# Gated stage: half of the second head pair's block scores ahead of the samples' statistic, and the latents' low halves on GpSimd in place of VectorE

## The chip, the cores and the metric

The kernel runs on one core of a Trainium2 chip. The metric is the device time of one launch in microseconds (us), as the median of three runs. The core has five engines with their own instruction queues that meet through semaphores: TensorE (PE; its weight loads are listed apart as PEld), VectorE (DVE), ScalarE (ACT), GpSimd (POOL) and SyncE (SP). Each engine works through its queue in order.

## What is computed

The reference is one inference step of a two-layer streaming encoder over 512 prompt tokens and 8 sample sequences of 16 tokens (640 columns in all). Each layer is a feed-forward half step, a token mixer and a second feed-forward half step. The change lies in the mixer alone, where a gated linear attention (GLA, 4 heads) and a latent attention (MLA, 8 heads) share one input projection:

```
def gla_block(q, k, v, logg, s0):
    b = jnp.cumsum(logg, axis=2)
    ...
    att = jnp.einsum('bhtk,bhsk,bhtsk->bhts', q, k, decay)
    o = jnp.einsum('bhts,bhsv->bhtv', att, v) + jnp.einsum('bhtk,bhkv->bhtv', q * jnp.exp(b), s0)
    s1 = jnp.exp(b_last[:, :, 0, :])[..., None] * s0 + jnp.einsum('bhsk,bhsv->bhkv', k * jnp.exp(b_last - b), v)

o = rmsnorm(o, norm_g) * jax.nn.silu(gog.reshape(B, L, GLA_HEADS, GLA_DV))
q = (rmsnorm(cq, qnorm_g) @ w_uq).reshape(B, L, MLA_HEADS, MLA_NOPE + MLA_ROPE)
ckv = rmsnorm(ckv_raw, kvnorm_g)
```

## The kernel before

Activations lie with features on the 128 partitions and the 640 tokens along the columns. Most products are made in three passes from a rounded high half (`_hi`) and the rest, the low half (`_lo`): high by high, high by low, low by high (`mm3`, lines 1099 to 1103). ScalarE makes the high halves by a cast, another engine the low halves by a subtraction `lo = t - hi`. For most weight tiles of the mixer (`w_lo`) that is GpSimd, in the loop at line 531 over units of 128 x 1024, one per weight tile; each waits for ScalarE's cast of its unit (`whi_done`).

The order on every engine is written out by hand. Per layer the gated stage has two head pairs, j = 0 and 1, and 8 prompt blocks of 64 tokens (`NCH`) beside the samples.

On TensorE (`mix_pe`) the calls from line 1499 on set the order. `gla_att(j)` makes the scores of the 8 blocks, 4 small matmuls per block (line 1391), and then the scores of the samples (line 1395); `gla_keys(j)` transposes the decayed keys; `gla_states(j)` makes the blocks' state additions (line 1426); `gla_sample_states(j)` those of the samples (line 1442); `gla_out(j)` the outputs; `gla_stats(j)` the sums of squared outputs over three spans of columns (`OSPAN`), one matmul each (line 1496). The third span is the samples'. For the first pair, each of the three waits for DVE to be done with the PSUM bank that it writes: the third waits for the first of the two additions that DVE's `sample_states(0)` makes (line 2269), since bank 3 holds what is added there.

On DVE (`mix_dve`) the order from line 2302 on is: scores of pair 0 masked, decays of pair 1, block states carried, latents normalised (line 2312), `decays_out(1)` (q_sub, k_sub and k_dec of the second pair, lines 2194 to 2210), `sample_states(0)` (lines 2264 and 2269), `block_queries(1)` (lines 2185 and 2186), `gla_finish(0)` (outputs scaled, lines 2276 and 2281), `gla_scores(1)` (second pair's scores masked, lines 2225 to 2235), then the low halves of the five latent tiles (line 2327: three of the query latent `qn_lo`, two of the key and value latent `c_lo`, 128 x 640 each), then `gla_carry(1)` (lines 2250 and 2252), which waits for the second pair's block states.

On ScalarE (`mix_act`) the casts of the three query latent tiles to `qn_hi` (line 910) stand ahead of the first pair's output statistics (lines 930 and 934). Then four DMA issues (lines 940 to 943) wait for the scores of the samples of pair 1, and behind them come the casts to `c_hi` (line 916), the copy of the block keys `kd_t` for the second pair (lines 883 and 884), for which `gla_states(1)` on TensorE waits, and the casts of two weight units.

The low halves of the latents are read by the query projections (`qn_lo`) and the key and value projections (`c_lo`), behind the gated stage; they wait for them through the signal `clo`.

## Time and profile before

| what | us |
|---|---|
| timed runs: median (lowest to highest) of 3 | 2605.49 (2604.93 to 2606.4) |
| profiled execution, its own time | 2603.59 |
| its span, first to last instruction | 2601.6 |
| TensorE busy | 2513.9 (97%) |
| DVE busy | 1523.7 (59%) |
| ScalarE busy | 1074.4 (41%) |
| GpSimd busy | 385.2 (15%) |
| gated stage of layer 0, from the first scores to the query projections | 634.71 to 687.34 |

A row of the timeline gives the start of a group of instructions of one line and the stretch from the first one's start to the last one's end, then engine, line, operation, tiles written and read, shapes and how many; in brackets stands how long the engine was idle before it and what ended that. Of each fp32 matmul of the scores the trace has two records. The duration of an instruction that has begun and stands still for another engine includes the standing. The granted clock (PEclk) is 1.00 at 2.4 GHz and 0.50 at 1.2 GHz.

### The profile page before, as it was taken

The numbers are of one execution on the slowest core, as the hardware profiler recorded it, in microseconds if no ns is written. First come the engines' busy times: TensorE is split into PE (matmuls) and PEld (weight loads), VectorE is DVE, ScalarE is ACT, GpSimd is POOL, SyncE is SP. The second block draws the span as 40 slices with busy tenths as digits, with TensorE's granted clock in tenths as the row PEclk, the third lists the DMA queues.
The fourth block names the chain that finished last, engine by engine and source line by source line (L and its number), as shares of the span: only waits on it lengthen the run. The fifth ranks groups of instructions, "written<-read, shape, count | busy, mean of one in ns | idle before, by whom it ended". The sixth has DMA issues, their size and how long they took to land.

```text
span 2601.6 us, 42179 instructions
## 1 busy us (share of the span) xinstructions
PE 2513.9 (97%) x17052; PEld 2356.7 (91%) x17052; DVE 1523.7 (59%) x2623; ACT 1074.4 (41%) x1823; POOL 385.2 (15%) x160
## 2 busy tenths in 40 slices
PE   7999999999899999999999999999999999999998
PEld 4899999999778899999998999999988798999997
DVE  5746636634853773755677365466356638647374
ACT  5433424433553541433454244244235526425243
POOL 0020110332111002020200202022312010200203
PEclk9999999999899999999999999999999999999999
DMA  6443424221421342433424244232216111312222
GB/s 256 150 143 114 162 95 149 98 95 58 152 78 34 113 146 98 147 129 114 146 98 163 98 146 138 90 106 95 82 33 190 39 50 52 103 58 97 82 75 96
DMA packets 83566, 283.84 MB, mean 109 GB/s; under 512 B 9936, under 2 KB 14960, under 8 KB 82864
## 3 DMA queue, kind: packets, MB, share of 16 engines
q1 hardware_dynamic: 76976, 263.80, 29.9%
q10 hardware_dynamic: 6400, 17.37, 2.3%
q8 instruction: 136, 2.23, 0.4%
q14 instruction: 54, 0.44, 0.1%
HBM read 274.68 MB, written 6.46 MB: 108 GB/s over the span
## 4 chain that ended last, share of the span: by engine, by line
PE 85%; DVE 8%; issue 3%; ACT 2%; DMA 1%; SPq 0%; ACTq 0%; DVEq 0%
PE bank L1139 13%; PE bank L1141 12%; PE bank L1140 12%; PE bank L1101 12%; PE bank L1102 12%; PE bank L1103 12%; PE bank L1111 2%; DVE t_lo L1781 1%; PE bank L1391 1%; PE bank L1642 1%; DMA araw<-in_wada 1%; PE bank L1613 1%; PE bank L1359 1%; PE bank L1361 1%; PE bank L1360 1%
## 5 line engine op out<-in xcount | busy, mean ns | idle before, releaser
L1139 PE MATMUL bank<-t_hi,w_hi 128*128 128x320 f32 x2400 | 750.7, 313 | 16.2 <-ACT g L730 9.3
L1141 PE MATMUL bank<-t_hi,w_lo 128*128 128x320 f32 x2400 | 742.5, 309 | 0.0
L1140 PE MATMUL bank<-t_lo,w_hi 128*128 128x320 f32 x2400 | 741.9, 309 | 0.0
L522 POOL TENSOR_TENSOR w_lo<-raw,w_hi 128x1024 fp32r<-128x1024 f32 x156 | 385.0, 2473 | 2185.0 <-ACT w_hi L541 2185.0
L1139 PEld LDWEIGHTS bank<-t_hi,w_hi 128*128 128x128 f32 x2400 | 451.6, 188 | 71.8 <-issue 64.3
L1140 PEld LDWEIGHTS bank<-t_lo,w_hi 128*128 128x128 f32 x2400 | 451.3, 188 | 0.0
L1141 PEld LDWEIGHTS bank<-t_hi,w_lo 128*128 128x128 f32 x2400 | 451.3, 188 | 0.0
L1101 PE MATMUL bank<-h_hi,w_hi 128*128 128x320 f32 x1408 | 436.7, 310 | 0.9 <-DVE h_lo L2091 0.9
L1103 PE MATMUL bank<-h_hi,w_lo 128*128 128x320 f32 x1408 | 435.1, 309 | 0.0
L1102 PE MATMUL bank<-h_lo,w_hi 128*128 128x320 f32 x1408 | 435.0, 309 | 0.0
L541 ACT CAST w_hi<-raw 128x1024 fp32r<-128x1024 f32 x176 | 183.8, 1048 | 320.3 <-PE bank L1103 266.6
L1101 PEld LDWEIGHTS bank<-h_hi,w_hi 128*128 128x128 f32 x1408 | 264.3, 188 | 3.9 <-DVE h_lo L2091 2.0
L1102 PEld LDWEIGHTS bank<-h_lo,w_hi 128*128 128x128 f32 x1408 | 264.3, 188 | 0.3
L1103 PEld LDWEIGHTS bank<-h_hi,w_lo 128*128 128x128 f32 x1408 | 264.3, 188 | 0.0
L1952 DVE SCALAR_TENSOR_TENSOR x<-bank,mod_g,x 128x192 f32<-128x192 f32 x112 | 46.6, 416 | 254.9 <-PE bank L1103 254.8
L1945 DVE SCALAR_TENSOR_TENSOR x<-bank,mod_g,x 128x320 f32<-128x320 f32 x112 | 61.6, 550 | 154.8 <-PE bank L1103 154.7
L551 ACT CAST w_hi<-s_t 128x1024 fp32r<-128x1024 f32 x80 | 84.1, 1051 | 145.8 <-DVE s_t L2018 97.9
L1101 PE MATMUL bank<-n_hi,w_hi 128*128 128x320 f32 x448 | 139.3, 311 | 5.0 <-DVE w_lo L2045 3.2
L1103 PE MATMUL bank<-n_hi,w_lo 128*128 128x320 f32 x448 | 138.4, 309 | 0.0
L1102 PE MATMUL bank<-n_lo,w_hi 128*128 128x320 f32 x448 | 138.4, 309 | 0.0
L556 ACT CAST w_hi<-s_t 128x1024 fp32r<-128x1024 f32 x80 | 84.2, 1053 | 100.8 <-PE bank L1103 51.4
L2063 DVE TENSOR_TENSOR up<-up,bank 128x320 f32<-128x320 f32 x80 | 39.0, 488 | 140.4 <-ACT up L745 140.4
(282 smaller groups left out, 4016.6 us busy)
## 6 DMA issues: line engine op xcount, KB each, us to landing
raw<-in_wmain SPq DMA_DIRECT2D x336, 512.0 KB, 3.6
araw<-in_wada SPq DMA_DIRECT2D x144, 512.0 KB, 4.5
x<-in_xT SPq DMA_DIRECT2D x1, 2560.0 KB, 14.9
pk_t<-in_pastkT SPq DMA_DIRECT2D x10, 256.0 KB, 3.9
pv<-in_pastv SPq DMA_DIRECT2D x10, 256.0 KB, 4.9
s_s<-in_s ACTq DMA_DIRECT2D x4, 512.0 KB, 5.1
glas<-s_s ACTq DMA_DIRECT2D x4, 512.0 KB, 3.6
uk_t<-in_ukT ACTq DMA_DIRECT2D x2, 1024.0 KB, 6.2
```

Source lines behind the costliest of these rows:

```text
L522: pool.tensor_tensor(w_lo[slot][:], raw[slot % 2][:].rearrange("p (c m) -> p c m", m=P), w_hi[slot][:].bitcast(F32), ALU.subtract).then_in ...
L541: act.copy(w_hi[w % 4][:], raw[at % 2][:].rearrange("p (c m) -> p c m", m=P)).then_inc(whi_done, 1)
L551: act.copy(w_hi[1][:], s_t[:]).then_inc(hib_done, 1)
L556: act.copy(w_hi[3][:], s_t[:]).then_inc(hic_done, 1)
L1101: pe.matmul(out, w_hi[w][:, c, :], r_hi, start=first, stop=False)
L1102: pe.matmul(out, w_hi[w][:, c, :], r_lo, start=False, stop=False)
L1103: return pe.matmul(out, w_lo[w][:, c, :], r_hi, start=False, stop=last)
L1111: mm = pe.matmul(ADA_ACC[t % 2][rows, :], c_st[:, j, :], araw[s][:, e * 512:(e + 1) * 512], start=(j == 0), stop=(j == DC - 1))
L1139: pe.matmul(out, hi, t_hi[i][:, c, :], start=first and c == 0, stop=False, skip_group_check=True)
L1140: pe.matmul(out, hi, t_lo[i][:, c, :], start=False, stop=False, skip_group_check=True)
L1141: mm = pe.matmul(out, lo, t_hi[i][:, c, :], start=False, stop=(c == 3), skip_group_check=True)
L1945: dve.scalar_tensor_tensor(out=x[:, m, cols[0]], in0=y0[:, 0:HALF], scalar=mod_g[:, m, 0:1], in1=x[:, m, cols[0]], op0=ALU.mult, op1=ALU.a ...
```

## The change

Two edits, both in the mixer.

On TensorE, `gla_att` is cut into a part that takes a range of blocks and `gla_att_samples`, and `gla_stats` takes the list of its spans. In the first pair nothing moves. In the second, blocks 0 to 3 now stand between the second and the third statistic of the first pair, blocks 4 to 7 behind the third. The signal for the block scores is sent by the last block.

The five subtractions of the latents' low halves are taken from DVE's queue and put into GpSimd's, in the same order and with the same waits for ScalarE's casts (`chi_out`). GpSimd's loop over the mixer's weight units is cut in two for that: units 4 to 19, the latents, units 20 to 31.

```diff
--- before.py
+++ after.py
@@ -522,11 +522,21 @@
                 pool.tensor_tensor(w_lo[slot][:], raw[slot % 2][:].rearrange("p (c m) -> p c m", m=P),
                                    w_hi[slot][:].bitcast(F32), ALU.subtract).then_inc(wlo_done, 1)
 
+            def latent_lows(l):
+                for c in range(QL + KL):
+                    chi_out.wait(pool, l, c)
+                    t, hi, lo = (cq[:, c, :], qn_hi[:, c, :], qn_lo[:, c, :]) if c < QL else \
+                        (ckv[:, c - QL, :], c_hi[:, c - QL, :], c_lo[:, c - QL, :])
+                    clo.send(pool.tensor_tensor(lo, t, hi.bitcast(F32), ALU.subtract))
+
             for l in range(DEPTH):
-                for first, count in ((2 * PL, 3 * DC), (mixw(0) + 4, MIX_U - 4), (plain(0, 1) + 2 * PL, 3 * DC)):
+                for first, count in ((2 * PL, 3 * DC), (mixw(0) + 4, U_UQ + 2 - 4), (mixw(0) + U_UQ + 2, MIX_U - U_UQ - 2),
+                                     (plain(0, 1) + 2 * PL, 3 * DC)):
                     if first == mixw(0) + 4:
                         for k in range(2):
                             low(mixw(l) + k, k)
+                    elif first == mixw(0) + U_UQ + 2:
+                        latent_lows(l)
                     pool.wait_ge(wlo_done, l * WPL + first)
                     with pool.Fori(0, count // 4) as i:
                         for k in range(4):
@@ -1370,7 +1380,7 @@
                 proj(U_CKV, (1, 2), (((gv_out, 3),), ((gv_out, 4),)))
                 proj(U_CKV + 1, (3, 6), (((cq_out, 0),), ((cq_out, 1),)))
 
-                def gla_att(j):
+                def gla_att(j, blocks):
 
                     b = GLA_BANKS[j]
                     qk_ready.wait(pe, l, 4 * j + 1)
@@ -1380,7 +1390,7 @@
                     else:
                         kdt_out.wait(pe, l, 1)
                         ds_out.wait(pe, l, 0)
-                    for n in range(NCH):
+                    for n in blocks:
                         for i in range(NSUB):
                             ln = SUB * (i + 1)
                             at = NCH * SUB * i * (i + 1) // 2 + n * ln
@@ -1389,7 +1399,11 @@
                                 :, n // 2, :, i * SUB:(i + 1) * SUB]
                             t0 = n * CH + i * SUB
                             mm = pe.matmul(dst, k_sub[:, at:at + ln], q_sub[:, :, t0:t0 + SUB], start=True, stop=True)
-                    att_mm.send(mm)
+                    if n == NCH - 1:
+                        att_mm.send(mm)
+
+                def gla_att_samples(j):
+                    b = GLA_BANKS[j]
                     if j:
                         ds_out.wait(pe, l, 3)
                     att_mm.send(pe.matmul(bank[b["AS"]][:, 0:2 * P], k_sub[:, KHAT[NSUB]:KHAT[NSUB] + P],
@@ -1483,9 +1497,10 @@
                                        start=False, stop=True, skip_group_check=True)
                     o_mm.send(mm)
 
-                def gla_stats(j):
+                def gla_stats(j, spans):
                     b = GLA_BANKS[j]
-                    for i, (c0, c1) in enumerate(OSPAN):
+                    for i in spans:
+                        c0, c1 = OSPAN[i]
                         osq.wait(pe, l, 3 * j + i)
                         if j == 0:
                             ds_out.wait(pe, l, (0, 1, 2)[i])
@@ -1496,7 +1511,8 @@
                         ost_mm.send(pe.matmul(bank[b["ST"][i]][:, 0:c1 - c0], ones[:], o_sq[:, c0:c1],
                                               start=True, stop=True))
 
-                gla_att(0)
+                gla_att(0, range(NCH))
+                gla_att_samples(0)
                 gla_keys(0)
 
                 def latent_stats(c):
@@ -1518,13 +1534,16 @@
                     latent_stats(c)
                 gla_out(0)
                 gla_sample_states(0)
-                gla_stats(0)
-                gla_att(1)
+                gla_stats(0, (0, 1))
+                gla_att(1, range(NCH // 2))
+                gla_stats(0, (2,))
+                gla_att(1, range(NCH // 2, NCH))
+                gla_att_samples(1)
                 gla_keys(1)
                 gla_states(1)
                 gla_sample_states(1)
                 gla_out(1)
-                gla_stats(1)
+                gla_stats(1, (0, 1, 2))
 
 
                 for h in range(MH):
@@ -2318,13 +2337,6 @@
                 gog_out.wait(dve, l, 7)
                 gla_finish(0)
                 gla_scores(1)
-                for c in range(QL + KL):
-                    chi_out.wait(dve, l, c)
-                    t, hi, lo = (cq[:, c, :], qn_hi[:, c, :], qn_lo[:, c, :]) if c < QL else \
-                        (ckv[:, c - QL, :], c_hi[:, c - QL, :], c_lo[:, c - QL, :])
-                    if c == 0:
-                        lat_n.last(dve, l)
-                    clo.send(dve.tensor_tensor(lo, t, hi.bitcast(F32), ALU.subtract))
 
                 gla_carry(1)
 
```

On TensorE, at the statistics of the first pair and the scores of the second (`o_sq` and `ones` make the statistic, `q_sub` and `k_sub` the scores), before:

```order
L1442 MATMUL bank<-v_g,kd_s 64x128 x16
L1496 MATMUL bank<-o_sq,ones 128x512 x2
L1496 MATMUL bank<-o_sq,ones 128x256
L1391 MATMUL bank<-q_sub,k_sub 16x2x16
L1391 MATMUL bank<-q_sub,k_sub 32x2x16
L1391 MATMUL bank<-q_sub,k_sub 48x2x16
L1391 MATMUL bank<-q_sub,k_sub 64x2x16
...
L1395 MATMUL bank<-q_sub,k_sub 128x256
```

and after:

```order
L1456 MATMUL bank<-v_g,kd_s 64x128 x16
L1511 MATMUL bank<-o_sq,ones 128x512 x2
L1401 MATMUL bank<-q_sub,k_sub 16x2x16
L1401 MATMUL bank<-q_sub,k_sub 32x2x16
L1401 MATMUL bank<-q_sub,k_sub 48x2x16
L1401 MATMUL bank<-q_sub,k_sub 64x2x16
...
L1511 MATMUL bank<-o_sq,ones 128x256
...
L1409 MATMUL bank<-q_sub,k_sub 128x256
```

The third statistic (128x256) now has 16 of the 32 score matmuls ahead of it and 16 behind it.

On GpSimd, between the weight units 19 and 20 of the mixer (the slots of `w_lo` are numbered; the branches are those of the loop), the difference:

```order
 L522 TENSOR_TENSOR w_lo_63<-raw_55,w_hi_59 128x1024
-L531 REGISTER_ALU
-L531 COMPARE_AND_BRANCH
-L531 UNCONDITIONAL_BRANCH
-L531 ISA
+L541 REGISTER_ALU
+L541 COMPARE_AND_BRANCH
+L530 TENSOR_TENSOR qn_lo<-cq,qn_hi 128x640 x3
+L530 TENSOR_TENSOR c_lo<-ckv,c_hi 128x640 x2
+L541 UNCONDITIONAL_BRANCH
+L541 ISA
 L522 TENSOR_TENSOR w_lo_60<-raw_54,w_hi_56 128x1024
```

The five subtractions stand between two loops over weight units, so they run when ScalarE's casts are there, whatever DVE is doing.

On DVE, at the end of the second pair's masked scores and the carry that follows, before:

```order
L2228 TENSOR_TENSOR att<-bank,bd 128x256
L2235 TENSOR_TENSOR kd_s<-bank,seqm 128x1024
L2327 TENSOR_TENSOR qn_lo<-cq,qn_hi 128x640 x3
L2327 TENSOR_TENSOR c_lo<-ckv,c_hi 128x640 x2
L2250 COPY s_p<-bank 128x128
L2252 SCALAR_TENSOR_TENSOR s_p<-s_p,elast,bank 128x128 x7
```

and after:

```order
L2247 TENSOR_TENSOR att<-bank,bd 128x256
L2254 TENSOR_TENSOR kd_s<-bank,seqm 128x1024
L2269 COPY s_p<-bank 128x128
L2271 SCALAR_TENSOR_TENSOR s_p<-s_p,elast,bank 128x128 x7
L2344 TENSOR_TENSOR r_k<-kg,r_sin 32x640
```

The carry stands directly behind the masked scores.

## Rows read from the trace of the kernel before

**Rows 1.** Page: busy us (share) x instructions; shares of the chain by engine.
```profile
PE 2513.9 (97%) x17052; PEld 2356.7 (91%) x17052; DVE 1523.7 (59%) x2623; ACT 1074.4 (41%) x1823; POOL 385.2 (15%) x160
...
PE 85%; DVE 8%; issue 3%; ACT 2%; DMA 1%; SPq 0%; ACTq 0%; DVEq 0%
```

**Rows 2.** Timeline of TensorE, layer 0: start, us, engine, line, operation, shapes [idle before].
```profile
655.61 1.98 PE L1496 MATMUL bank<-o_sq,ones 128*128 128x512 f32 x4
660.60 1.19 PE L1496 MATMUL bank<-o_sq,ones 128*128 128x256 f32 x2 [3.01 <-DVE s_s L2269]
661.72 6.79 PE L1391 MATMUL bank<-q_sub,k_sub 128*16 128x32 f32 x64
...
674.08 3.68 PE L1426 MATMUL bank<-v_g,kd_t 128*64 128x128 f32 x32 [3.34 <-ACT kd_t L884]
```

**Rows 3.** Timeline of TensorE, the same place in layer 1.
```profile
1944.88 1.19 PE L1496 MATMUL bank<-o_sq,ones 128*128 128x256 f32 x2 [3.01 <-DVE s_s L2269]
...
1958.34 3.27 PE L1426 MATMUL bank<-v_g,kd_t 128*64 128x128 f32 x32 [3.34 <-ACT kd_t L884]
```

**Rows 4.** Chain that ended last, layer 0: start, us, what.
```profile
659.77 0.70 DVE s_s L2269
...
669.76 0.33 ACTq L940
...
673.44 0.59 ACT kd_t L884
```

**Rows 5.** Windows: stretch, us, busy by engine, granted clock, DMA share, GB/s.
```profile
658.00:661.00 3.00, 0.40 (x1) 0.43 (x2) 2.97 (x4) 1.85 (x4) 0.00 (x0) 0.93 0.00 0
661.00:662.00 1.00, 1.00 (x6) 0.34 (x5) 0.91 (x4) 0.17 (x1) 0.00 (x0) 0.50 0.00 0
...
1944.00:1946.00 2.00, 1.12 (x2) 0.50 (x2) 1.88 (x6) 0.14 (x1) 0.00 (x0) 0.50 0.00 0
```

**Rows 6.** Timeline of TensorE, layer 0, scores of the first pair.
```profile
634.71 4.45 PE L1391 MATMUL bank<-q_sub,k_sub 128*16 128x32 f32 x64
```

**Rows 7.** Timeline of DVE, layer 0, from the scaled outputs to the carry.
```profile
666.21 0.48 DVE L2281 SCALAR_TENSOR_TENSOR gog<-o_sq,gain,gog 128x256 f32<-128x256 f32 x1
668.55 1.79 DVE L2225 TENSOR_TENSOR att<-bank,tri 16x128 f32<-16x128 f32 x8 [1.86 <-PE bank L1391]
...
670.77 1.23 DVE L2235 TENSOR_TENSOR kd_s<-bank,seqm 128x1024 f32<-128x1024 f32 x1
671.91 2.29 DVE L2327 TENSOR_TENSOR qn_lo<-cq,qn_hi 128x640 fp32r<-128x640 f32 x3
...
676.16 0.29 DVE L2250 COPY s_p<-bank 128x128 f32<-128x128 f32 x1 [0.50 <-PE bank L1426]
...
677.87 1.50 DVE L2252 SCALAR_TENSOR_TENSOR s_p<-s_p,elast,bank 128x128 f32<-128x128 f32 x4 [0.27 <-PE bank L1426]
```

**Rows 8.** Timeline of ScalarE, layer 0, casts of the latents.
```profile
656.73 1.96 ACT L910 CAST qn_hi<-cq 128x640 fp32r<-128x640 f32 x3
...
671.59 1.35 ACT L916 CAST c_hi<-ckv 128x640 fp32r<-128x640 f32 x2 [7.94 <-issue]
```

**Rows 9.** Timeline of GpSimd, layer 0.
```profile
622.19 2.41 POOL L522 TENSOR_TENSOR w_lo<-raw,w_hi 128x1024 fp32r<-128x1024 f32 x1 [4.63 <-ACT w_hi L541]
625.03 2.80 POOL L522 TENSOR_TENSOR w_lo<-raw,w_hi 128x1024 fp32r<-128x1024 f32 x1 [0.43 <-ACT w_hi L541]
675.17 5.03 POOL L522 TENSOR_TENSOR w_lo<-raw,w_hi 128x1024 fp32r<-128x1024 f32 x2 [47.34 <-ACT w_hi L541]
```

**Rows 10.** Timeline of DVE, layer 0, key decays of the first and second pair.
```profile
625.48 2.90 DVE L2206 TENSOR_TENSOR k_sub<-k_sub,gk 128x512 f32<-128x512 f32 x1
...
656.98 0.68 DVE L2206 TENSOR_TENSOR k_sub<-k_sub,gk 128x512 f32<-128x512 f32 x1
657.58 0.28 DVE L2208 TENSOR_TENSOR k_sub<-k_sub,gk 128x128 f32<-128x128 f32 x1
657.78 0.82 DVE L2210 TENSOR_TENSOR k_dec<-k_dec,gk 128x640 f32<-128x640 f32 x1
```

## Prediction

> **What bounds the kernel now.** I read the page's busy shares and chain first, then TensorE's timeline through the gated stage of layer 0, the chain of waits there, the granted clock by stretch, and the timelines of VectorE (DVE), ScalarE (ACT) and GpSimd over the same stretch. TensorE is busy 97% of the span and holds 85% of the chain [rows 1], so a change outside it pays only where TensorE stands still. In the stage that the change touches it stands still twice per layer. After the two wide statistics of the first head pair (655.61 to 657.59) it waits 3.01 us until 660.60, ended by the sample states on DVE, and after the second pair's scores and transposes it waits 3.34 us until 674.08, ended by ScalarE's copy of the block keys [rows 2]. Layer 1 repeats both waits to the hundredth [rows 3], so I work out layer 0 and double it.
>
> What feeds those waits matters more than their length. In the chain, DVE's first addition to the sample states (659.77, 0.70 us) comes directly before TensorE's third statistic, and scores then lead to ScalarE's DMA issue at 669.76 and its key copy at 673.44 [rows 4]. So DVE between 657 and 660.5 is on the path, and so is everything that delays it. And the first wait has a second price: the granted clock is 0.93 in the mean of 658 to 661 and 0.50 from then on, and in layer 1 0.50 from 1944 [rows 5]. That is a fall from 2.4 to 1.2 GHz, and the 64 records of the second pair's scores then take 6.79 us [rows 2], where the same 64 of the first pair took 4.45 us at the high clock [rows 6].
>
> **Half of the scores ahead of the third statistic.** Four of the eight blocks (32 of 64 records) go into the first wait. They need k_sub of DVE (line 2208), which before ends at 657.86, so by themselves they fit: 4.45 / 2 = 2.2 us at the high clock, 6.79 / 2 = 3.4 us at the low one, against a wait to 660.60 or later. What stays behind the statistic is the other half, 3.4 us at the low clock. So this edit takes 6.79 - 3.4 = 3.4 us off the path per layer. The statistic itself is not delayed by it as long as DVE releases it later than the half ends. Nothing is added in number: the same matmuls, the same signals, one statistic moved past 16 matmuls on TensorE's queue alone.
>
> **The latents' low halves leave DVE.** The five passes at line 2327 run from 671.91 to 0.50 us before 676.16, 3.75 us, and then DVE waits 0.50 us for TensorE's block states [rows 7]. Taking them away therefore gives nothing by itself: the carry that follows cannot start before those states, whose own start is set by ScalarE's copy at 673.44 [rows 4]. The 3.75 us become slack on DVE, and the next paragraphs need 1.6 us of it.
>
> **The same five passes on GpSimd.** GpSimd's program order puts them behind the weight tiles of units 18 and 19, the last of which ends at 625.03 + 2.80 = 627.83, so it is idle and only waits for ScalarE's casts. Those of the query latents start at 656.73 and take 1.96 us for three [rows 8], so the first ends at about 656.73 + 1.96 / 3 = 657.4. So three GpSimd passes could start at about 657.5, 658.1 and 658.7 at the earliest, in the very window in which DVE is on the path. Before, GpSimd was idle there.
>
> What GpSimd does to DVE is in the trace. A GpSimd subtraction of 1024 columns takes 2.41 us alone (622.19), and 2.80 us when it begins while DVE is in a two-input operation [rows 9]. DVE's k_sub multiply of 512 columns, both operands in SBUF, takes 0.68 us alone at 656.98, but 2.90 us at 625.48, where a GpSimd pass had been issued at 625.03 and ended at 627.83 [rows 9, 10]. It lost 2.22 us to a pass of 2.41 us: whoever is issued first runs and the other stands, with 0.19 us of overlap. Operations that read PSUM and one SBUF operand do not pay: four carry steps take 1.50 us while GpSimd works from 675.17 for 5.03 us [rows 7, 9]. The Trainium skill, page SBUF — State Buffer, section Who interferes with whom, states this as a rule: a DVE instruction with two SBUF inputs contends with a GpSimd instruction that reads SBUF, and the one issued first holds the shared pair for its whole length. The trace agrees with 2.90 against 0.68 us, and the rule speaks against this change, for without it the sum would be that of rival C.
>
> The length of a 640-column pass stands in no row. By columns alone it is 2.41 x 640 / 1024 = 1.51 us. With a fixed part as DVE has (0.28 us at 128 columns, 0.82 at 640 [rows 10], so 0.15 fixed) it is 1.56 us. The upper bound is no shrinking at all, 2.41. I take 1.54, between the two that rest on a slope; nothing in the rows makes a pass of such length independent of its columns. The Trainium skill, GPSIMD Engine Reference, section 2.1 Instruction dispatch, gives about 2.5 cycles per element for a two-input body; an estimate by that page at its 1.2 GHz is 1.33 us for 640 columns and 2.13 for 1024, so with the 0.28 us that the measured 2.41 leaves over 1.61 us, and the sum below would be 0.2 us more per layer.
>
> DVE's operations in that window with two SBUF inputs are k_sub (2208), k_dec (2210) and the decay of the sample states (2264). GpSimd's first pass is issued at 657.5, just ahead of line 2208 at 657.58 [rows 10]; the later ones are ready when the one before ends, while DVE's next is issued only as its previous one finishes. So I expect them to alternate: pass, 2208, pass, 2210, pass, 2264. Each pass costs DVE 1.54 - 0.19 = 1.35 us, three cost 4.05 us. The first addition to the sample states then ends at 659.77 + 0.70 + 4.05 = 664.5, and k_sub at 657.86 + 1.35 = 659.2. The half scores run from about 659.3 to 661.5 (or 662.7 at the low clock) and are hidden; TensorE waits before them (1.7 us) and behind them (some 3 us).
>
> **What is next.** The output scaling on DVE moves from an end at 666.21 + 0.48 = 666.7 to 670.75, while the scores of all blocks are done at 668.5 + 4.05 - 3.4 = 669.2. So DVE's mask multiplies start at 670.75 instead of 668.55, 2.2 us later, and kd_s ends at 674.2 instead of 672.0 [rows 7]. The carry needs DVE free by 676.16 + 0.65 = 676.8, so these 2.2 us are covered by the removed passes. ScalarE's DMA issues, c_hi casts and key copy follow the scores and move by 0.65 us. The two c_lo passes on GpSimd start behind the casts of 671.59 [rows 8], at about 673, and meet only DVE operations that read PSUM; GpSimd's next weight tiles go from 675.17 to about 676, well ahead of the query projections that use them, which start after all of this.
>
> **Sum.** Per layer 4.05 us of DVE delay, less 3.4 us of scores taken off the path: +0.65 us. Two layers: +1.3 us. The profiled execution took 2603.59 us (span 2601.6, with 2.0 around it), so it would take 2604.9. The median of the three timed runs is 2605.49, 1.9 above the profiled one; on that base the time is 2606.8.
>
> **Rivals.**
> A. GpSimd loses one turn, so that only two passes lie ahead of the sample states: delay 2.7, less 3.4, is -0.7 us per layer and the time 2604.1. For it: the lead over line 2208 is some 0.1 us. Against it: the later turns have a clear order.
> B. The clock holds. The wait of 3.01 us is now cut into about 1.7 and 3 us with work between; if the clock stays at 2.4 GHz in a layer, the remaining half takes 2.2 instead of 3.4 us and the statistic, at half its 1.19 us, 0.6 less. That is -1.8, so -1.15 per layer in place of +0.65: 2605.0 with one layer, 2603.2 with both. Against it: the second wait is as long as the one that dropped the clock.
> C. No blocking: the GpSimd passes run beside DVE. Then the statistic stays at 660.60 and the half scores are gained, 3.4 us per layer at the low clock. With the first wait filled the clock may hold too: statistic 0.6 and half 2.2 end at 663.4, where before the scores end at 668.5, a gain of 5.1 us. That is -6.8 to -10.2 for both layers, some 2597. Against it stand the rows of 2.90 us.
> D. Slower: GpSimd's 640-column pass does not shrink from 2.41 us. It then costs DVE 2.22 each and 6.65 in all, less 3.4 is +3.25 per layer, and the time 2612. It decides from a pass of (3.4 + 2.6) / 3 + 0.19 = 2.2 us on, for then it costs 2.6 us per layer. Nothing in the rows has GpSimd at another width, so it is not excluded.
>
> **How the numbers follow.** Forecast 0.60, A 0.09, B 0.13, C 0.08, D 0.10. A measurement of this kernel can tell about 0.2%, 5.2 us. The forecast, A and B lie within it (0.82, of which I give 0.01 to each side), C is faster, D slower: faster 0.09, same 0.80, slower 0.11. The predicted time is 2606.8. The range reaches down to B in both layers together with the run to run spread of 1.5 us, 2601.5, and up to a pass of about 2.0 us, (1.81 x 3 - 3.4) x 2 = +4.1 us, with the same spread: 2611.
>
> **What would show it.** The GpSimd passes of qn_lo at about 657.5 with 1.5 to 1.6 us each; lines 2208, 2210 and 2264 of before taking 1.3 to 1.4 us longer each; the third statistic at 664.6; half of the scores ahead of it in the middle of a wait; the clock at 0.5 behind it; no DVE wait of half a microsecond but of over 2 us ahead of the carry. If the third statistic still starts at 660.6, the blocking is wrong and the kernel is faster; if it starts past 666.5, the pass is longer than I took and it is slower.

## The result and the profile after

The changed kernel is slower, by a quarter of a per cent: 2612.28 us against 2605.95 us, medians of eight runs each, a ratio of 1.0024 with a 95% interval of 1.0015 to 1.0033. A second series of 11 runs gave 2609.67 against 2605.51, a ratio of 1.0015 (1.0006 to 1.0025). So it costs some 4 to 6 us where 1.3 were predicted; the first median lies 1.3 us above the top of the predicted range, the second inside it. The profiled execution took 2612.29 us, its span is 2610.5 us.

The timeline of TensorE in layer 0 of the changed kernel answers to [rows 2]. The whole stage begins 3.28 us later in this trace than in that of before (first row below, against 634.71 in [rows 6]), so times are compared from the stage's start on. The last row is the first query projection, which ends the stage.

```profile
637.99 4.45 PE L1401 MATMUL bank<-q_sub,k_sub 128*16 128x32 f32 x64
...
658.89 1.98 PE L1511 MATMUL bank<-o_sq,ones 128*128 128x512 f32 x4
662.54 2.26 PE L1401 MATMUL bank<-q_sub,k_sub 128*16 128x32 f32 x32 [1.67 <-DVE k_sub L2227]
667.90 1.19 PE L1511 MATMUL bank<-o_sq,ones 128*128 128x256 f32 x2 [3.10 <-DVE s_s L2288]
669.02 3.43 PE L1401 MATMUL bank<-q_sub,k_sub 128*16 128x32 f32 x32
...
678.01 3.68 PE L1440 MATMUL bank<-v_g,kd_t 128*64 128x128 f32 x32 [3.34 <-ACT kd_t L894]
681.48 2.81 PE L1456 MATMUL bank<-v_g,kd_s 128*64 128x128 f32 x32
...
692.11 0.38 PE L1111 MATMUL bank<-qn_hi,w_hi 128*128 128x320 f32 x1
```

The two rows of before that are still missing for the comparison are the sample states of the second pair and the first query projection:

```profile
677.54 1.97 PE L1442 MATMUL bank<-v_g,kd_s 128*64 128x128 f32 x32
...
687.34 0.38 PE L1101 MATMUL bank<-qn_hi,w_hi 128*128 128x320 f32 x1
```

Counted from the stage's start, the block states begin after 674.08 - 634.71 = 39.37 us before and 678.01 - 637.99 = 40.02 us now: 0.65 us later. The whole stage takes 52.63 us before and 54.12 now, 1.49 more. So 0.84 us come behind the block states, and one row holds them: the sample states take 2.81 instead of 1.97 us.

In layer 1 the stage went from 52.20 to 54.12 us, 1.92 more: 0.67 up to the block states and 1.25 behind them. There the block states took 3.27 us before [rows 3] and 3.68 now, the sample states 1.91 before (first row) and 2.81 now:

```profile
1961.45 1.91 PE L1442 MATMUL bank<-v_g,kd_s 128*64 128x128 f32 x32
```

```profile
1964.84 3.68 PE L1440 MATMUL bank<-v_g,kd_t 128*64 128x128 f32 x32 [3.34 <-ACT kd_t L894]
1968.30 2.81 PE L1456 MATMUL bank<-v_g,kd_s 128*64 128x128 f32 x32
```

DVE and GpSimd in the same place, answering to [rows 10] (0.28 and 0.82 us for the first two lines before). The decay of the sample states took 1.22 us before:

```profile
658.52 1.22 DVE L2264 TENSOR_TENSOR s_s<-s_s,elast 128x1024 f32<-128x1024 f32 x1
```

Now:

```profile
660.86 1.63 DVE L2227 TENSOR_TENSOR k_sub<-k_sub,gk 128x128 f32<-128x128 f32 x1
662.41 2.15 DVE L2229 TENSOR_TENSOR k_dec<-k_dec,gk 128x640 f32<-128x640 f32 x1
664.48 2.55 DVE L2283 TENSOR_TENSOR s_s<-s_s,elast 128x1024 f32<-128x1024 f32 x1
```

```profile
660.79 5.16 POOL L530 TENSOR_TENSOR qn_lo<-cq,qn_hi 128x640 fp32r<-128x640 f32 x3 [29.68 <-ACT qn_hi L920]
676.32 3.04 POOL L530 TENSOR_TENSOR c_lo<-ckv,c_hi 128x640 fp32r<-128x640 f32 x2 [10.37 <-ACT c_hi L926]
```

Three passes of GpSimd, three operations of DVE that read two SBUF operands, each longer by 1.33 to 1.35 us, 4.01 in all. The two later passes meet no DVE operation of that kind and take 1.52 us each. The Trainium skill (SBUF — State Buffer, Who interferes with whom) has it that the pair of SBUF ports that the two engines share is an exclusive lock, and that the order of issue decides who is blocked; the trace agrees: GpSimd leads by 0.07 us and DVE's 0.28 us become 1.63.

What the clock did shows in the windows of both kernels (stretch, length, busy time by engine, granted clock, DMA share, GB/s). Before:

```profile
660.00:661.00 1.00, 0.40 (x1) 0.43 (x2) 1.00 (x2) 0.00 (x0) 0.00 (x0) 0.79 0.00 0
661.00:665.00 4.00, 4.00 (x34) 2.90 (x33) 3.83 (x8) 1.82 (x4) 0.00 (x0) 0.50 0.01 4
...
677.00:678.00 1.00, 1.00 (x16) 1.00 (x14) 0.70 (x3) 0.00 (x0) 1.00 (x2) 0.68 1.12 352
```

After:

```profile
664.00:666.00 2.00, 0.80 (x12) 0.60 (x11) 2.00 (x2) 0.00 (x0) 1.95 (x1) 1.00 0.00 0
666.00:668.00 2.00, 0.10 (x1) 0.13 (x1) 1.97 (x3) 0.00 (x0) 0.00 (x0) 0.56 0.00 0
668.00:672.00 4.00, 4.00 (x32) 2.90 (x33) 3.83 (x8) 1.82 (x4) 0.00 (x0) 0.50 0.02 4
...
680.00:682.00 2.00, 2.00 (x22) 2.00 (x22) 1.53 (x5) 0.00 (x0) 2.00 (x2) 0.50 0.91 254
682.00:684.00 2.00, 2.00 (x28) 2.00 (x26) 1.86 (x5) 0.00 (x0) 2.00 (x1) 0.68 0.96 370
```

A mean of 0.79 over 1 us is 0.42 us at half clock, so before the clock is low from 660.6 to 677.6; after, by the same reading of 0.56 and 0.68, from 666.2 to 683.3. That is 17.1 us in both, although half of the scores, 3.4 us of work at the low clock, no longer lie in it. In their place it holds 1.7 us of waiting ahead of the third statistic (666.2 to 667.90) and 1.8 us of sample states (681.48 to 683.3), which before began as the clock came back.

The same reading, from windows of half a microsecond, for both layers (us from the stage's start):

| | before, layer 0 | before, layer 1 | after, layer 0 | after, layer 1 |
|---|---|---|---|---|
| clock falls | 25.9 | 25.0 | 28.2 | 28.2 |
| block states begin | 39.4 | 39.4 | 40.0 | 40.0 |
| clock comes back | 42.9 | 42.1 | 45.3 | 45.3 |
| query projections begin | 52.6 | 52.2 | 54.1 | 54.1 |

The low stretch lasts 17.1 us in all four. It came 2.4 and 3.2 us later, the block states only 0.65 and 0.67.

### The profile page after: what moved, and what is told of

Its sections match the earlier page's. It is cut to its first block, busy times and chain, and to the rows that moved or that the text cites. A ratio compares the mean times of both kernels' runs of the same rounds, so it can differ in the third digit from the quotient of the medians.

```text
span 2610.5 us, 42183 instructions
## 1 busy us (share of the span) xinstructions
PE 2517.4 (96%) x17052; PEld 2360.0 (90%) x17052; DVE 1524.1 (58%) x2613; ACT 1073.9 (41%) x1823; POOL 399.9 (15%) x170
## 4 chain that ended last, share of the span: by engine, by line
PE 86%; DVE 7%; issue 3%; ACT 2%; DMA 1%; SPq 0%; ACTq 0%; DVEq 0%
PE bank L1149 13%; PE bank L1151 12%; PE bank L1150 12%; PE bank L1111 12%; PE bank L1113 12%; PE bank L1112 12%; PE bank L1121 2%; PE bank L1661 1%; DMA araw<-in_wada 1%; DVE t_lo L1800 1%; PE bank L1632 1%; PE bank L1369 1%; PE bank L1370 1%; PE bank L1371 1%; PE bank L1675 1%
## 5 line engine op out<-in xcount | busy, mean ns | idle before, releaser
L566 ACT CAST w_hi<-s_t 128x1024 fp32r<-128x1024 f32 x80 | 84.3, 1053 | 101.7 <-PE bank L1113 51.4
```

The costliest lines, as they stand in the source:

```text
L566: act.copy(w_hi[3][:], s_t[:]).then_inc(hic_done, 1)
```

## The experiments

**The two edits apart.** The first keeps the scores cut and leaves the five latent passes on DVE (edit against the changed kernel):

```
-                    elif first == mixw(0) + U_UQ + 2:
-                        latent_lows(l)
...
                 gla_scores(1)
+                for c in range(QL + KL):
+                    chi_out.wait(dve, l, c)
...
+                    clo.send(dve.tensor_tensor(lo, t, hi.bitcast(F32), ALU.subtract))
```

> Undoes the GpSimd edit alone: the latents' low halves are back on DVE, half of the second pair's scores stay ahead of the third statistic. Theory (the GpSimd passes hold up DVE's two-input operations, which costs 4.0 us per layer ahead of the third statistic): DVE releases the third statistic as in the kernel before, about 2.9 us after the second one ends, TensorE fills most of that with the 32 score records, and the stage is 3 to 4 us shorter per layer than before: about 2598 to 2600 us. Rival 1 (the cut order on TensorE itself is what costs): as the changed kernel or between, 2607 to 2612. Rival 2 (the cost is chance in clock drops elsewhere in the program): the stage gains but the total stays within 2604 to 2608.

Measured: 2611.46 us, ratio 1.0029 (1.0017 to 1.0042): slower, where a gain was expected. TensorE's rows show that the edit did what it should and where it was lost:

```profile
662.10 0.67 PE L1501 MATMUL bank<-o_sq,ones 128*128 128x256 f32 x2 [0.42 <-DVE s_s L2278]
662.70 2.26 PE L1391 MATMUL bank<-q_sub,k_sub 128*16 128x32 f32 x32
...
669.99 3.17 PE L1430 MATMUL bank<-v_g,kd_t 128*64 128x128 f32 x32 [3.86 <-ACT kd_t L884]
...
680.83 2.05 PE L1467 MATMUL bank<-att,v_g 128*128 128x128 f32 x8 [5.46 <-DVE s_p L2261]
```

The wait ahead of the statistic is down to 0.42 us, the clock holds through the second half (2.26 us) and the block states start 33.78 us into the stage instead of 39.37. Then TensorE stands 5.46 us for DVE's carry. DVE and GpSimd say why:

```profile
671.39 6.36 DVE L2336 TENSOR_TENSOR qn_lo<-cq,qn_hi 128x640 fp32r<-128x640 f32 x3
...
679.15 0.28 DVE L2259 COPY s_p<-bank 128x128 f32<-128x128 f32 x1
```

```profile
671.09 5.25 POOL L522 TENSOR_TENSOR w_lo<-raw,w_hi 128x1024 fp32r<-128x1024 f32 x2 [41.76 <-ACT w_hi L541]
```

With everything earlier, ScalarE casts the next weight units earlier too, GpSimd's two weight tiles start just ahead of DVE's latent passes, and those take 6.36 instead of 2.29 us [rows 7]. In the kernel before the tiles started at 675.17, when DVE's five passes were nearly done [rows 7, 9]. It is the same blocking with the work exchanged. The time lies where the first rival had it (the cut order itself costs), but that rival falls with the later passes below, which have the same order and are faster than before.

The second keeps TensorE's order of before and moves only the passes to GpSimd (edit against the kernel before):

```
+                    elif first == mixw(0) + U_UQ + 2:
+                        latent_lows(l)
...
                 gla_scores(1)
-                for c in range(QL + KL):
-                    chi_out.wait(dve, l, c)
...
-                    clo.send(dve.tensor_tensor(lo, t, hi.bitcast(F32), ALU.subtract))
```

> Does the GpSimd edit alone: five latent passes on GpSimd, TensorE's order as before. Theory: the third statistic comes about 4.0 us later than before in each layer and nothing gives it back, so each layer is 4 to 5 us longer: 2613 to 2617 us. Rival 1 (the passes are harmless, the cut order costs): 2602 to 2606, and the third statistic at its old distance from the second.

Measured: 2618.29 us, ratio 1.0054 (1.0040 to 1.0067), just above the expected range. TensorE's wait for the sample states grew from 3.01 to 7.03 us, so the passes alone delay it by 4.02 us:

```profile
665.69 1.19 PE L1506 MATMUL bank<-o_sq,ones 128*128 128x256 f32 x2 [7.03 <-DVE s_s L2279]
666.81 6.79 PE L1401 MATMUL bank<-q_sub,k_sub 128*16 128x32 f32 x64
```

The stage takes 56.44 and 57.36 us in the two layers, 3.8 and 5.2 more than before, and the clock is low for 20.5 us in each. Against this run, the changed kernel shows what the cut scores are worth with the passes on GpSimd: 2.3 and 3.2 us, where 3.4 were predicted.

**The same passes at another time.** GpSimd waits until DVE has masked the second pair's scores, and then works beside operations that read PSUM:

```
             def latent_lows(l):
+                att_out.wait(pool, l, 2)
                 for c in range(QL + KL):
```

> The changed kernel, with one wait more on GpSimd: its latent passes wait until DVE has masked the second pair's block scores, so that they fall beside DVE operations that read PSUM. Theory: the first addition to the sample states ends as in the kernel before, the half scores fill TensorE's wait, and DVE is free of the five subtractions ahead of the carry: 4 to 5.5 us shorter per layer than before, 2595 to 2598 us. Rival 1 (the cut order costs): 2607 or more. Rival 2 (GpSimd's share of the code or of its weight tiles costs, whenever the passes run): 2606 to 2612.

Measured: 2599.68 us, ratio 0.9980 (0.9971 to 0.9989), faster than both kernels, though not by as much as expected. The stage takes 49.63 us in both layers. The price moved to the stage's end: GpSimd's queue of five passes and two weight tiles now reaches into DVE's rotary step and the decay of the second pair's sample states, which takes 3.21 instead of 1.22 us and keeps the query projections waiting:

```profile
680.15 5.82 POOL L522 TENSOR_TENSOR w_lo<-raw,w_hi 128x1024 fp32r<-128x1024 f32 x2
```

```profile
683.85 3.21 DVE L2284 TENSOR_TENSOR s_s<-s_s,elast 128x1024 f32<-128x1024 f32 x1
```

```profile
687.93 0.38 PE L1112 MATMUL bank<-qn_hi,w_hi 128*128 128x320 f32 x1 [1.89 <-DVE s_s L2289]
```

**The clock's share.** The changed kernel with TensorE kept at work in the wait of 3.10 us, by six matmuls in excess whose result nobody reads:

```
                 gla_att(1, range(NCH // 2))
+                for _ in range(6):
+                    pe.matmul(bank[0][:, 256:512], ones[:], o_sq[:, 0:256], start=True, stop=True)
                 gla_stats(0, (2,))
```

> The changed kernel with six more matmuls of 256 columns between the first half of the scores and the third statistic, into columns that the second half overwrites, so that TensorE is busy in its 3.1 us wait. The work is in excess of what is computed. Theory of the clock (part of the cost is that the clock falls in that wait and comes back only behind the block states): the third statistic stands where it stood in the changed kernel, the clock stays at 1.00 over it and the second half of the scores takes 2.2 to 2.3 us instead of 3.43; each layer gains 1.8 to 3 us against the changed kernel: 2606 to 2609 us. If the clock has no part in it: 2612.

Measured: 2606.06 us, ratio 1.0003 (0.9994 to 1.0012), some 4 to 6 us less than the changed kernel, although work was added and the blocking is all there. In layer 1 the clock held up to the block states (it was low for 3.4 us from 1961.9 on):

```profile
1950.46 2.86 PE L1540 MATMUL bank<-o_sq,ones 128*128 128x256 f32 x12
1953.64 0.67 PE L1511 MATMUL bank<-o_sq,ones 128*128 128x256 f32 x2 [0.32 <-DVE s_s L2290]
1954.24 2.26 PE L1401 MATMUL bank<-q_sub,k_sub 128*16 128x32 f32 x32
```

The second half takes 2.26 instead of 3.43 us, and the stage 51.03, 3.1 less than in the changed kernel. In layer 0 of the same execution the clock fell all the same, already in the first half of the scores, ahead of the added matmuls:

```profile
660.04 2.74 PE L1401 MATMUL bank<-q_sub,k_sub 128*16 128x32 f32 x32 [1.67 <-DVE k_sub L2229]
```

The added matmuls then took 5.49 us and delayed the statistic, the clock came back at 668.2, ahead of the second half, and fell once more at 675.1; the stage took 54.87. So filling a wait is no sure remedy. Where the clock held, it was worth 3.1 us in a layer; the two stages of this trace together are 2.4 us shorter than those of the changed kernel, and the rest of the 4 to 6 us is not accounted for by it.

**A shorter queue on GpSimd.** On top of the later passes, the two of the key latents go back to DVE:

```
-                for c in range(QL + KL):
+                for c in range(QL):
                     chi_out.wait(pool, l, c)
...
                 gla_scores(1)
+                for c in range(KL):
+                    chi_out.wait(dve, l, QL + c)
...
+                    clk.send(dve.tensor_tensor(c_lo[:, c, :], ckv[:, c, :], c_hi[:, c, :].bitcast(F32), ALU.subtract))
```

> On top of e3_later_passes: GpSimd keeps the three passes of the query latents (still behind the scores' mask multiplies), and the two of the key latents go back to DVE, ahead of the carry. In e3's trace the five passes and the two weight tiles behind them kept GpSimd at work from 672.05 to 685.97, and the last of them held DVE's decay of the second pair's sample states (3.21 us instead of 1.22), behind which TensorE waited 1.89 us. My theory: with 3.1 us less on GpSimd it is done at about 681.5 to 683, ahead of that decay, and the wait of 1.89 goes; the two passes on DVE take 1.5 us from 673.6 on, the carry ends some 0.9 later at 678.3 and its products are read from 679.0 on, so that costs nothing. About 1.9 us per layer: 2594.5 to 2598. Rival: the carry is on the path there and the outputs come later by 0.9 us or more; then 2598 to 2602.

Measured: 2598.98 us, ratio 0.9972 (0.9963 to 0.9981); stage 48.35 us. The gain in the stage is 1.28 us per layer, not 1.9, and the time is just above the expected range: the decay is free again (1.23 us), but the two passes on DVE are blocked by GpSimd's three (2.89 instead of 1.5 us).

**ScalarE's order.** On top of that, the key casts and the copy of the block keys ahead of the four DMA issues:

```
+                    if j == 0:
+                        for c in range(KL):
+                            lat_n.wait(act, l, 6 + 2 * c + 1)
+                            chi_out.send(act.copy(c_hi[:, c, :], ckv[:, c, :]))
+                        block_keys(1)
                     ds_out.wait(act, l, 4 * j + 3)
```

> On top of e5_split_lows: ScalarE casts the key latents and copies the second pair's block keys ahead of its four DMA issues (0.34 to 0.46 us each in e3's trace, from 667.76 to 669.55) instead of behind them. In e3's trace TensorE waits 3.86 us for that copy, and the clock falls in that wait. My theory: the copy ends at about 669.5 instead of 672.0, TensorE's block states start 2.5 us earlier, then the sample states wait for DVE's kd_s (673.6), so some 1.9 us per layer are gained, and up to 1.5 more where the clock stays at 2.4 GHz: 2588 to 2593 if e5 comes out near 2596. Rival: the transfers issued later (the rotary tables, the stores of the states that the carry waits for) are the next to be late; then no gain against e5.

Measured: 2598.39 us, ratio 0.9971 (0.9960 to 0.9981): nothing against the run before it, and the stage again 48.35 and 48.34 us. The wait for the key copy did shrink from 3.86 to 1.1 us. Why that gave nothing shows in layer 1, where the clock stayed at full speed through the stage:

```profile
1948.71 1.97 PE L1442 MATMUL bank<-v_g,kd_t 128*64 128x128 f32 x32 [1.16 <-ACT kd_t L895]
1952.94 1.97 PE L1458 MATMUL bank<-v_g,kd_s 128*64 128x128 f32 x32 [2.27 <-DVE kd_s L2256]
1957.31 1.13 PE L1479 MATMUL bank<-att,v_g 128*128 128x128 f32 x8 [2.40 <-DVE s_p L2273]
```

TensorE now waits for DVE three times (the third time 0.67 us, ahead of the query projections), and the windows of that layer show DVE, the third of the busy times, at work almost without a gap:

```profile
1948.00:1952.00 4.00, 1.97 (x32) 1.73 (x32) 3.92 (x13) 2.62 (x4) 0.62 (x1) 1.00 0.83 288
1952.00:1956.00 4.00, 1.97 (x32) 1.73 (x32) 3.96 (x5) 0.00 (x0) 4.00 (x3) 1.00 0.07 28
```

In layer 0 of the same execution the clock was low for 13.6 us (from 662.2 to 675.8, by the same reading as above), and the stage took as long:

```profile
662.00:666.00 4.00, 3.79 (x29) 2.78 (x30) 3.83 (x9) 2.56 (x6) 0.00 (x0) 0.52 0.01 4
...
674.00:678.00 4.00, 4.00 (x43) 3.83 (x40) 3.72 (x10) 0.00 (x0) 4.00 (x2) 0.78 0.32 43
```

In both layers the query projections wait at the end for DVE's sample states (0.20 and 0.67 us), as they did in the run before it (0.63 and 0.69). DVE has become the bound of the stage, and neither my theory nor the rival (late transfers) had named it for this run.

The same edit on the changed kernel alone:

> The changed kernel with that same move of ScalarE's key copy ahead of its four DMA issues, and nothing else. In the changed kernel's trace the copy ends 3.34 us after the transposes and TensorE waits for it at the low clock. My theory: the fall of the clock lasts for a time (17.1 us in both traces) and not for an amount of work; the block states start 2.0 us earlier, all of them and more of what follows then lie in the low stretch, so that of the 4.0 us for both layers some 1 to 2 us are given back: 2609.5 to 2611. Rival: the time behind the copy moves with the copy alone, as my prediction had it for all that follows: 4 us, 2608.

Measured: 2604.20 us, ratio 0.9998 (0.9988 to 1.0007), 5.5 us less than the changed kernel in the same series. Both expectations were too small. The wait for the copy fell from 3.34 to 1.06 us, and the clock came back earlier as well:

```profile
673.97 3.68 PE L1441 MATMUL bank<-v_g,kd_t 128*64 128x128 f32 x32 [1.06 <-ACT kd_t L894]
677.43 2.10 PE L1457 MATMUL bank<-v_g,kd_s 128*64 128x128 f32 x32
```

```profile
664.00:668.00 4.00, 1.87 (x10) 1.18 (x10) 3.86 (x7) 0.63 (x2) 0.19 (x1) 0.52 0.01 4
...
676.00:678.00 2.00, 2.00 (x24) 2.00 (x22) 1.89 (x5) 0.67 (x1) 2.00 (x1) 0.55 1.08 380
```

Low from 664.2 to 677.8, 13.6 us: the low stretch is not of one length, and my theory of a fixed one falls. Its end follows the block states more nearly: it comes 3.6 us behind their start in the first trace of before, 5.3 us in that of the changed kernel and 3.8 us here; but over the other runs it comes 2.7 to 6.0 us behind, so that is no rule either. The stage takes 51.15 and 51.32 us, 2.8 to 3.0 us per layer less: in layer 0, 2.3 of wait and 0.7 in the sample states (2.10 instead of 2.81).

**Without GpSimd, at the best place.** The kernel before with the scores cut and ScalarE's new order, all five passes on DVE, and GpSimd's two weight tiles held back until they are done:

```
+                    elif first == mixw(0) + U_UQ + 2:
+                        clo.wait(pool, l, 4)
```

> The kernel before with the scores cut, ScalarE's key latents and block keys ahead of its four DMA issues (as in e6_keys_first), all five latent passes left on DVE, and GpSimd's two weight tiles held back until those passes are done, so that they cannot stand in their way. Beside e6 it tells what the move to GpSimd is worth in its best place. In e6's trace DVE is busy without a gap from the stage's middle to its end and TensorE waits for it in layer 1 at the full clock (2.27, 2.40 and about 0.6 us): DVE is the bound there, and GpSimd's passes cost it 2.90 instead of 1.50 us at the key latents and 1.47 + 2.86 instead of 1.64 us at the rotary step, 4.1 us in all, to take 2.3 us of its own passes away. My theory: here DVE does the 3.75 us of passes itself and loses about 1.9 us to the two weight tiles in the rotary step, so that it ends within 0.5 us of e6: stage 48 to 49 us per layer, 2597 to 2600. Rival 1: the move to GpSimd pays where it is late enough, so that without it 2 us or more per layer come back: 2602 to 2605. Rival 2: blocking costs more than I count, and without it the kernel is faster still: under 2596.

Measured: 2598.95 us, ratio 0.9981 (0.9972 to 0.9990), as expected; its interval overlaps those of the three fast versions with passes on GpSimd. The stage is longer than expected, 50.04 us in both layers, and so 1.7 us per layer longer than in the version with the keys first; the rest of the program took less time in this trace (2496.2 us against 2500.1). So even at its best place the move to GpSimd gives nothing that the whole times can tell (ratios of 0.9981 without it and 0.9971 with it, from two series); the stages of one trace each speak for a gain of 3.4 us in both layers, and whether that stands in the median stays open.

**Both kernels once more**, for a second trace each:

> The changed kernel once more, unedited, for a second trace. What it tells apart: in the first pair of traces the stage accounts for 3.4 us of the difference and lone low stretches of the clock elsewhere (at 41.6, 574.1 and 912.0 in the trace of the changed kernel, none of them in that of the kernel before) for the rest. If those come by chance, they stand elsewhere here, the stage is again 54.1 us in both layers, and the sum outside the stage differs from 2502.2; the time again 2609 to 2615. If the changed kernel causes them, they stand at the same places.

> The kernel before once more, unedited, for a second trace of it. What it tells: how much of the difference outside the gated stage comes by chance. In the first trace of before the stage took 52.62 and 52.20 us and all that lies outside it 2496.7 us, the least of all traces so far (2497.5 to 2502.2). If the lone low stretches of the clock outside the stage come by chance, this trace has the stage within 0.3 us again and 2498 to 2501 us outside it; if the kernel before is faster outside the stage by itself, again about 2496.7.

Measured: 2609.67 us (eleven runs) and 2606.09 us (one run). From the starts of the first pair's scores and of the first query projection in the four traces:

| trace | stage, layer 0 | stage, layer 1 | all outside the two stages |
|---|---|---|---|
| before | 52.6 | 52.2 | 2496.8 |
| before, second | 51.4 | 52.2 | 2500.5 |
| after | 54.1 | 54.1 | 2502.3 |
| after, second | 54.1 | 54.0 | 2500.5 |

The stage of the changed kernel repeats to 0.1 us. That of before varies by 1.3 with the clock, where 0.3 was expected: in its second trace the low stretch of layer 0 began later and lasted 13.6 us, and the 64 records of the scores took 5.91 us instead of 6.79:

```profile
664.94 5.91 PE L1391 MATMUL bank<-q_sub,k_sub 128*16 128x32 f32 x64
```

The stage thus accounts for 3.3 to 4.6 us of the difference. Outside it the clock falls at a handful of places, for 3.4 us each. Near 803, 1858, 2088 and 2191 us it did so in all four traces, near 42 us in one trace of each kernel, near 574 us in both of the changed kernel and in before's second, but not in its first:

```profile
574.00:577.00 3.00, 3.00 (x15) 2.45 (x15) 2.96 (x2) 0.00 (x0) 2.64 (x1) 1.00 0.47 175
```

```profile
574.00:577.00 3.00, 3.00 (x9) 2.21 (x8) 2.93 (x4) 1.57 (x2) 3.00 (x2) 0.57 0.07 11
```

Near 911 us it fell in both traces of the changed kernel and in neither of before; so of the three places named ahead of these runs (41.6, 574.1 and 912.0 us) two came again in the changed kernel and one did not. The nearest two traces of the two kernels differ by 0.1 us or less outside the stage. Whether the change also makes such falls more frequent stays open: four traces cannot tell.

## Why the prediction was right and wrong

**Right: the blocking.** A 640-column pass was taken at 1.54 us, and the two later ones took 1.52 each (the prediction's other estimate, 1.61, was too long); the three that meet DVE alternate with lines 2208, 2210 and 2264 of before in the order that was forecast; the delay of the sample states was put at 4.05 us and is 4.01 in the changed kernel, 4.02 with the move alone. That the price per pass came out so well is partly luck: the 0.19 us of overlap was the difference to a pass of 2.41 us, while the pass in that row took 2.80 and ended 0.55 us ahead of DVE's multiply of 0.68, an overlap of 0.13. Rival C (no blocking), A (a lost turn) and D (a pass of 2.2 us or more) fall with these rows.

**Right: the cover and the waits.** Half of the scores lies in the middle of the wait, with 1.67 us ahead of it (forecast 1.7) and 3.10 behind it (forecast some 3). The removed passes became slack: DVE waits 2.82 us ahead of the carry, where over 2 were forecast. The block states start 0.65 us later, as forecast.

**Wrong: the sum.** The prediction lets the key copy "follow the scores and move by 0.65 us", and its sum, "4.05 us of DVE delay, less 3.4 us of scores taken off the path", takes these 0.65 us for the whole price of a layer. Up to the block states both terms came out: 4.01 us less 3.36. The step that failed is what it put at nothing: all that stands behind the block states was to move with them and take no longer, as if the clock came back with them. It came back 2.4 and 3.2 us later than before, against 0.65 and 0.67 for the block states, so it was low for 5.3 us from their start on in both layers, where before it had been 3.6 and 2.7. The first edit took 3.4 us of work at the low clock out of the low stretch, but with both edits the stretch was as long as before, 17.1 us, with waiting and sample states in place of the scores. So of the 3.4 us saved, 0.84 are paid again in layer 0 and 1.25 in layer 1. The price of a layer is 1.49 and 1.92 us in place of 0.65; two layers make +3.4 us in the first pair of traces and up to 4.6 over all four, where the sum had 1.3.

Two runs show that this is the clock and not another wait. In layer 1 of the run with the wait filled the blocking is the same and work is added, but the clock held up to the block states, and the stage took 3.1 us less. In the run with the key copy moved the clock came back earlier, and the sample states were at 2.10 us again. What sets the length of a low stretch stays open: it was 20.5 us with the passes alone (so there the cut scores did shorten it), and 13.6 with the key copy moved and in one layer of before's second trace. Nor is it shown which of the two edits brings the clock back late: with the passes alone it came back 5.1 us behind the start of the block states in layer 1 and 3.2 in layer 0.

This is not the whole of the miss. With +3.4 us on the predicted base the time would be 2608.9, inside the range; the first series measured 3.4 us more and the second 0.8 more. The first pair of traces differs by 5.5 us outside the stage as well, the nearest pair by 0.1 or less, and no run shows how much of that the change brings.

**Half seen: rival B.** It asked only whether the clock holds in the wait that is cut in two. The fall did come, as the forecast said (where it did not, in layer 1 of the run with the wait filled, the gain was 3.1 us and not the 1.8 of the rival); what no rival asked was where the clock comes back, and what work stands there then.

**The level.** The base of 2605.5 held: before measured 2605.95 and 2605.51. The run to run spread was set at 1.5 us, from three runs; over the 30 runs of one series before goes from 2602.68 to 2609.44, over its 19 runs the changed kernel from 2604.93 to 2615.36. The range was too narrow for that reason too. (Its lower end should read 2603.2 - 1.5 = 2601.7; nothing hangs on it.)

## What to carry to other kernels

A pass that leaves a busy engine is not free on the other one: here a low half costs DVE 0.75 us when DVE makes it and 1.35 us when GpSimd makes it beside a DVE operation with two SBUF operands, so first look at what runs on the far side at the time when its inputs come ready, and hold it back to where DVE reads PSUM. Where TensorE's clock is low, work that is moved out of the low stretch is a full gain only if the stretch gets shorter with it; look in the windows for the row where the granted clock comes back, and ask what stands there afterwards. The best version here, 2598.4 us, has the changed kernel's order on TensorE, three later passes on GpSimd, two on DVE and an earlier key copy; 2599.0 without the earlier copy cannot be told from it, nor can the 2599.0 of the version without any pass on GpSimd, timed in another series.

## What the runs showed of the hardware

- The clock can fall in one layer and hold in the other in one execution of a program whose two layers have the same waits: in the version with the keys first, layer 0 ran 13.6 us at half clock behind waits of 0.33 and 0.43 us, and layer 1 none behind the same waits. What decides it stays open.
- Blocking lengthens GpSimd's side too: three passes of 640 columns took 4.55 us beside DVE operations that read PSUM (later passes), 5.16 us against the three operations of the changed kernel and 5.72 us (shorter queue) where DVE's own passes on SBUF fell among them; two weight tiles took 4.66 to 5.82 us.
- A stage can have a second bound right behind the first: with the waits on TensorE's side cut, it took 48.35 us at half clock in one layer and 48.34 at full clock in the other, since DVE set its length.
